# A float32 hybrid decoder trunk on one core: modulation vectors loaded by input tiles and placed anew, the start and the mixer's tail reordered

## What was changed

The matrix of a vector is loaded as four chunks of two input tiles with all 1024 outputs, where it was two output halves of two chunks each, and multiplied 256 columns at a time, where it was 128. A vector's result is turned by two matmuls against `pick`, nine columns out of each 32 of the identity, where it was two transposes. Vectors 8 and 15, 16, 17 have other places: 8 after layer 0's mixer (in place of twelve matmuls on the identity), 15 before and 16 inside layer 1's mixer, 17 after it as before. The requests for the matrices stand behind other units. The prompt's rows are requested first, on the queue of the weights; unit 1 is requested ahead of slices 2 and 3. In the mixer's tail VectorE adds up only tiles 0 and 1, residuals are taken in groups, TensorE sums the rest, the state rows are turned after the variance, and the square root stands ahead of the copy of the rows. The low part of the second up unit after the mixer is made in two halves.

```diff
@@ -80,19 +80,13 @@
-    AFTER = {2: (9, 1), 3: (15, 1), 4: (20, 1), 5: (26, 1), 6: (32, 0), 7: (38, 0), 8: (53, 1), 9: (60, 1),
-             10: (68, 1), 11: (77, 0), 12: (85, 1), 13: (92, 1), 14: (98, 1), 15: (104, 1), 16: (110, 0),
-             17: (122, 0)}
-    FIRST_HALF = {AFTER[a][0]: a for a in AFTER if AFTER[a][1]}
-    ADA_BANK = {a: (6, 7, 6) for a in range(2, VECTORS)}
-    ADA_BANK[17] = (0, 1, 6)
-    LOAD_BEHIND = {2: (5, 6)}
-    for a in range(3, VECTORS):
-        first, apart = AFTER[a - 1]
-        LOAD_BEHIND[a] = (first + 6, first + 6 + apart)
-    LOAD_BEHIND[8], LOAD_BEHIND[17] = (47, 48), (115, 116)
+    AFTER = {2: 9, 3: 15, 4: 20, 5: 26, 9: 57, 10: 65, 12: 85, 13: 93, 14: 101}
+    FIRST_HALF = {AFTER[a]: a for a in AFTER}
+    LOAD_BEHIND = {2: (4, 4), 3: (15, 16), 4: (21, 22), 5: (26, 27), 6: (32, 33), 7: (38, 38), 8: (45, 46),
+                   9: (50, 51), 10: (63, 64), 11: (71, 72), 12: (82, 83), 13: (91, 92), 14: (99, 100), 15: (107, 108),
+                   16: (116, 116), 17: (123, 124)}
     BEHIND = {}
...
@@ -332,7 +329,7 @@
                     sync.wait_ge(ada_used, (a - 1) * CHUNKS + c + 1)
-                    sync.dma_start(ada_raw[:, c], ada_view[a // NMOD, a % NMOD, c // 2, c % 2])\
+                    sync.dma_start(ada_raw[:, c].rearrange("p (k d) -> p k d", d=D), ada_view[a // NMOD, a % NMOD, c])\
                         .then_inc(ada_landed[c], 16)
...
@@ -340,14 +337,16 @@
                     sync.wait_ge(ada_used, i - ADA_SLOTS + 1)
-                sync.dma_start(ada_raw[:, c].rearrange("p k d -> p (k d)").rearrange("p (k d) -> p k d", d=SLICE),
+                sync.dma_start(ada_raw[:, c].rearrange("p (k d) -> p k d", d=SLICE),
                                w_ada[0].rearrange("(k p) d -> p k d", p=P)[:, :, first:first + SLICE])\
+            sync.dma_start(x_rows[:], x_prompt.rearrange("o (a p) d -> p (o a) d", p=P)).then_inc(x_landed, 16)
             for i in range(2 * SLICES):
                 load_slice(i)
-                if i in (1, 3):
-                    load_unit(i // 2)
+                if i == 1:
+                    load_unit(0)
+                    load_unit(1)
             for g in range(2, ALL_UNITS):
...
@@ -495,48 +494,48 @@
-            def ada_part(a, h):
-                b = bank[ADA_BANK[a][h]]
+            def vector_half(a, h):
+                b = bank[6 + a % 2]
+                if h == 0:
+                    if a < 4:
+                        pe.wait_ge(prep_read, 4)
+                        pe.wait_ge(slice_read, 2 * SLICES)
+                    else:
+                        pe.wait_ge(mod_read, a - 3)
+                for c in (2 * h, 2 * h + 1):
+                    pe.wait_ge(ada_landed[c], (a + 1) * 16)
+                    for k in (2 * c, 2 * c + 1):
+                        for g in range(4):
+                            first = k % 2 * D + g * SLICE
+                            mm = pe.matmul(b[32 * g:32 * g + 32, 0:SLICE], cT[:, k, :],
+                                           ada_raw[:, c, first:first + SLICE], start=k == 0, stop=k == DT - 1,
+                                           tile_position=(0, 32 * g))
+                    mm.then_inc(ada_used, 1)
+            def vector_whole(a):
+                vector_half(a, 0)
+                vector_half(a, 1)
+            def vector_turn(a):
+                pe.wait_ge(part_ready, a - 1)
                 if a == 2:
...
+                    pe.wait_ge(pick_ready, 1)
+                b = bank[6 + a % 2]
+                for h in range(HALVES):
+                    mm = pe.matmul(b[:, SLICE + h * 4 * C:SLICE + (h + 1) * 4 * C], part[:, h * P:(h + 1) * P],
+                                   pick[:].rearrange("p g c -> p (g c)"), start=True, stop=True)
+                mm.then_inc(mod_out, 1)
                 if g in FIRST_HALF:
-                    ada_part(FIRST_HALF[g], 0)
+                    vector_half(FIRST_HALF[g], 0)
                 if g - 1 in FIRST_HALF:
-                    ada_part(FIRST_HALF[g - 1], 1)
+                    vector_half(FIRST_HALF[g - 1], 1)
                 if g - 2 in FIRST_HALF:
-                    ada_turns(FIRST_HALF[g - 2])
-            def keep_warm(b, n):
-                for _ in range(n):
-                    pe.matmul(b[:, 0:P], ident[:], ident[:], start=True, stop=True)
+                    vector_turn(FIRST_HALF[g - 2])
...
@@ -597,11 +596,17 @@
                 else:
-                    ready(pe, g0 + 1)
+                    if f:
+                        ready(pe, g0)
+                        pe.wait_ge(half_split, l + 1)
+                    else:
+                        ready(pe, g0 + 1)
                     for k in range(DT):
+                        if f and k == DT // 2:
+                            ready(pe, g0 + 1)
                         products(l, f, k)
                 if vector is not None:
-                    ada_turns(vector)
+                    vector_turn(vector)
                 for n in range(2, UP_UNITS):
...
@@ -671,19 +676,20 @@
                 n, s = l * 3 + 1, l * 14 + 5
-                pe.wait_ge(evicted, n * DT + 6)
+                pe.wait_ge(evicted, n * DT + 5)
                 stat(bank[MEAN], mean_w, zsum[:], True, False)
-                stat(bank[MEAN], mean_w, z[:, 5], False, False)
-                pe.wait_ge(evicted, n * DT + 7)
-                stat(bank[MEAN], mean_w, z[:, 6], False, False)
+                for m in (2, 3, 4):
+                    stat(bank[MEAN], mean_w, z[:, m], False, False)
                 pe.wait_ge(evicted, n * DT + 8)
-                stat(bank[MEAN], mean_w, z[:, 7], False, True).then_inc(mean_out, 1)
-                turn_rows(l)
+                for m in (5, 6, 7):
+                    mm = stat(bank[MEAN], mean_w, z[:, m], False, m == DT - 1)
+                mm.then_inc(mean_out, 1)
                 for m in range(DT):
                 mm.then_inc(var_out, 1)
+                turn_rows(l)
...
@@ -732,18 +738,16 @@
                 gap = vector + 1
-                if l == 0:
-                    ada_part(gap, 0)
-                    ada_part(gap, 1)
+                vector_whole(gap)
                     ready(pe, g0 + i)
-                    if i == 1 and l == 0:
-                        ada_turns(gap)
-                    if i == 2 and l == 0:
+                    if i == 1:
+                        vector_turn(gap)
+                    if i == 2:
                         pe.wait_ge(mod_read, gap - 1)
...
@@ -760,24 +764,17 @@
                 ffn_stats(l, 0)
-                vector = l * NMOD + (S3, SC3)[l]
-                ada_part(vector, 0)
-                ada_part(vector, 1)
+                vector = l * NMOD + S3
+                vector_whole(vector)
                 mixer(l, vector)
                 mixer_stats(l)
-                if l == 0:
-                    keep_warm(bank[6], 12)
-                else:
-                    ada_part(17, 0)
-                    ada_part(17, 1)
-                    pe.wait_ge(part_ready, (VECTORS - 2) * HALVES)
+                vector_whole(l * NMOD + G3)
                 pe.wait_ge(rows_ready, l + 1)
-                up_phase(l, 1, 17 if l else None)
+                up_phase(l, 1, l * NMOD + G3)
                 down_phase(l, 1)
                 if l == 0:
-                    ada_part(11, 0)
-                    ada_part(11, 1)
+                    vector_whole(11)
                     up_phase(1, 0, 11)
...
@@ -793,7 +790,6 @@
             act.dma_start(xs_rows[:], x_sample.rearrange("b o d -> (b o) d")).then_inc(x_landed, 16)
-            act.dma_start(x_rows[:], x_prompt.rearrange("o (a p) d -> p (o a) d", p=P)).then_inc(x_landed, 16)
             act.wait_ge(c_landed, 32)
...
@@ -806,20 +802,14 @@
-            def ada_copy(a, h):
-                act.wait_ge(ada_used, a * CHUNKS + 2 * h + 2)
-                act.activation(part[:, h], bank[ADA_BANK[a][h]][:, 0:P], ACT.Copy).then_inc(part_ready, 1)
-            def ada_copies(a):
-                ada_copy(a, 0)
-                ada_copy(a, 1)
+            def vector_copy(a):
+                act.wait_ge(ada_used, (a + 1) * CHUNKS)
+                act.activation(part[:], bank[6 + a % 2][:, 0:SLICE], ACT.Copy).then_inc(part_ready, 1)
-                if g in FIRST_HALF:
-                    ada_copy(FIRST_HALF[g], 0)
                 if g - 1 in FIRST_HALF:
-                    ada_copy(FIRST_HALF[g - 1], 1)
+                    vector_copy(FIRST_HALF[g - 1])
...
@@ -947,14 +936,12 @@
                     square(sq[:, a:a + 2], z[:, a:a + 2], less_mean, (l * 3 + 1) * DT + a + 2)
+                act.wait_ge(var_out, l * 3 + 2)
+                act.activation(rstd[:], bank[VAR][:, 0:T], ACT.Sqrt, bias=eps[:]).then_inc(std_ready, 1)
                 act.wait_ge(rows_out, l + 1)
                 act.activation(s_rows[0:96], bank[ROWS][0:96, :], ACT.Copy).then_inc(rows_ready, 1)
-                if l:
-                    ada_copies(17)
```

(107 more changed lines are left out.)

## The program it belongs to

```python
# D = 1024, T = 256 prompt rows + 8 samples = 264, D_FF = 2688, DEPTH = 2, float32
def layer(x, c, ...):
    mod = (silu(c) @ w_ada + b_ada).reshape(B, 9, D)       # w_ada: 1024 x 9216 a layer
    s1, sc1, g1, s2, sc2, g2, s3, sc3, g3 = mod
    x = LN(ALPHA*x + 0.5*(1+g1) * swiglu(x*(1+sc1)+s1, ffn1_wgu, ffn1_wdown))
    proj = (x*(1+sc2)+s2) @ w_in
    y_pool = pool_mixer(proj[:, :512])                     # window means, w_pool
    y_lru = rglru(causal_conv(proj[:, 512:1024])) * gelu(proj[:, 1024:])
    x = LN(ALPHA*x + (1+g2) * (concat(y_pool, y_lru) @ w_out))
    x = LN(ALPHA*x + 0.5*(1+g3) * swiglu(x*(1+sc3)+s3, ffn2_wgu, ffn2_wdown))
    # also out: the new pooling, convolution and recurrence states of each layer
```

## Baseline

| what | value |
|---|---|
| time, median of 3 runs | 1059.66 us (1057.15 to 1059.95) |
| profiled execution: its own time, and its span | 1059.47 us, 1057.5 us |
| TensorE matmuls busy | 1005.0 us (95%), 9548 instructions |
| VectorE busy, ScalarE busy | 620.1 us (59%), 455.3 us (43%) |
| mean granted TensorE clock | 0.982 |
| moved by DMA | 234.73 MB, mean 222 GB/s, highest of the 40 slices 319 GB/s |
| matmuls of vectors 2 to 17 (L511), 128 columns each | 2048 records, 61.5 us busy |
| share of the chain of waits on TensorE | 59% |

### One profiled run, no edit

How to read it: one execution, slowest core, us unless ns; L and a number is a source line. 1 busy time by engine, 2 the same in 40 slices (tenths; PEclk the granted TensorE clock), 3 DMA queues, 4 the chain that set the end, 5 groups by cost and what they waited for, 6 DMA issues and landing times.

```text
span 1057.5 us, 21707 instructions
## 1 busy us (share of the span) xinstructions
PE 1005.0 (95%) x9548; PEld 970.7 (92%) x9548; DVE 620.1 (59%) x929; ACT 455.3 (43%) x564; POOL 110.5 (10%) x171
## 2 busy tenths in 40 slices
PE   4798999999999999999999999999998989999996
PEld 2598999998988999999989999999897989999995
DVE  1364554457898664544577554455789756555464
ACT  2243443334484444433344444333448445443342
POOL 1420000000510420000006000000060032000000
PEclk9799999999999999999999999999998989999998
DMA  9978898877549679785956998797861627765521
GB/s 302 288 250 235 252 260 299 306 258 235 213 137 275 184 212 273 230 299 176 315 164 216 241 316 238 254 319 255 274 219 51 190 81 205 198 184 158 184 93 42
DMA packets 283329, 234.73 MB, mean 222 GB/s; under 512 B 7328, under 2 KB 249114, under 8 KB 283219
## 3 DMA queue, kind: packets, MB, share of 16 engines
q1 hardware_dynamic: 281136, 229.70, 70.5%
q0 software_dynamic: 1792, 2.54, 0.9%
q10 hardware_dynamic: 306, 1.12, 0.3%
HBM read 232.06 MB, written 1.78 MB: 221 GB/s over the span
## 4 chain that ended last, share of the span: by engine, by line
PE 59%; DVE 7%; DMA 2%; issue 1%; ACT 1%; SPq 0%; DVEq 0%; ACTq 0%
PE bank L485 18%; PE bank L486 18%; PE bank L487 17%; PE bank L511 3%; PE bank L496 2%; DMA raw<-in_ffn_wgu_dram 2%; ACT w_hi L807 1%; DVE w_lo L1019 1%; DVE rstd L1105 1%; DVE xc L1282 1%; DVE z L1095 0%; DVE z L1083 0%; PE bank L692 0%; DVE sq L1109 0%; DVE x L1453 0%
## 5 line engine op out<-in xcount | busy, mean ns | idle before, releaser
L485 PE MATMUL bank<-m_hi,w_hi 128*128 128x264 f32 x1664 | 480.9, 289 | 22.6 <-DVE m_lo L1126 10.7
L486 PE MATMUL bank<-m_lo,w_hi 128*128 128x264 f32 x1664 | 475.9, 286 | 0.0
L487 PE MATMUL bank<-m_hi,w_lo 128*128 128x264 f32 x1664 | 475.1, 286 | 0.0
L1019 DVE TENSOR_TENSOR w_lo<-raw,w_hi 128x2048 fp32r<-128x2048 f32 (+2 forms) x156 | 337.9, 2166 | 223.3 <-ACT w_hi L807 222.7
L807 ACT ACTIVATE w_hi<-raw 128x2048 fp32r<-128x2048 f32 (+2 forms) x156 | 280.1, 1797 | 186.6 <-PE bank L487 165.9
L485 PEld LDWEIGHTS bank<-m_hi,w_hi 128*128 128x128 f32 x1664 | 317.5, 191 | 28.4 <-issue 18.0
L486 PEld LDWEIGHTS bank<-m_lo,w_hi 128*128 128x128 f32 x1664 | 317.8, 191 | 0.1
L487 PEld LDWEIGHTS bank<-m_hi,w_lo 128*128 128x128 f32 x1664 | 316.4, 190 | 0.0
L485 PE MATMUL bank<-h_hi,w_hi 128*128 128x264 f32 x672 | 193.9, 288 | 0.0
L487 PE MATMUL bank<-h_hi,w_lo 128*128 128x264 f32 x672 | 191.0, 284 | 0.0
L486 PE MATMUL bank<-h_lo,w_hi 128*128 128x264 f32 x672 | 190.8, 284 | 0.0
(11 more groups left out here) (208 smaller groups left out, 542.0 us busy)
## 6 DMA issues: line engine op xcount, KB each, us to landing
raw<-in_ffn_wgu_dram SPq DMA_DIRECT2D x168, 512.0 KB, 5.3
ada_raw<-in_w_ada_dram SPq DMA_DIRECT2D x72, 1024.0 KB, 9.8
raw<-in_ffn_wdown_dram SPq DMA_DIRECT2D x48, 512.0 KB, 3.5
raw<-in_ffn_wdown_dram SPq DMA_DIRECT2D x48, 384.0 KB, 4.5
raw<-in_w_in_dram SPq DMA_DIRECT2D x24, 512.0 KB, 4.7
raw<-in_w_out_dram SPq DMA_DIRECT2D x16, 384.0 KB, 4.3
raw<-in_w_out_dram SPq DMA_DIRECT2D x8, 256.0 KB, 4.5
x_rows<-in_x_prompt_dram ACTq DMA_DIRECT2D x1, 1024.0 KB
```

What stands on the lines that cost most here:

```text
L485: pe.matmul(out, hi, r_hi, start=start, stop=False)
L486: pe.matmul(out, hi, r_lo, start=False, stop=False)
L487: mm = pe.matmul(out, lo, r_hi, start=False, stop=stop)
L1019: dve.tensor_tensor(w_lo[:, g % SLOTS, 0:n], raw[:, g % SLOTS, 0:n], w_hi[:, g % SLOTS, 0:n].bitcast(F32), ALU.subtract).then_inc(lo_split, 1)
```

## Forecast, written ahead of the run

The prediction took TensorE, busy 95% of the span, to bound the kernel. Its terms, 7.5 + 1.5 + 2 + 4.8 + 0.5 + 2 = 18 us less, gave 1042 us, range 1034 to 1052 us.

## On the chip

New time over old: 0.9861, so faster.

The changed kernel took 1044.22 us (median of 4 runs, 1042.97 to 1045.81), the kernel before 1059.16 us beside it: a ratio of 0.9861 (95% interval 0.9846 to 0.9877), or 15 us less. The profiled execution took 1043.07 us, its span is 1040.9 us, against 1057.5 us before.

A forecast was written before the change was run, and what follows sets the result against it.

The forecast's parts named there:

- the start: Kernel start: second unit requested before slices 2 and 3, so TensorE's 3.5 us wait should mostly go; 2 us gained.
- two vectors taken out of the up and down phases: Up and down phases: two of eleven vectors beside weight units go into waits, 2 x 3.7 = 7.5 us gained.
- half as many matmuls, twice as wide: Nine vectors left beside weight units: wider matmuls should trim each by about 0.2 us, 2 us in all.
- layer 0's mixer tail: Tail after layer 0's mixer: about 0.5 us gained, since the vector fills it.
- the clock in layer 1's mixer gap: Layer 1's mixer gap, clock 0.82 over 16 us: a vector fills it and holds the clock, 1.5 us gained.
- layer 1's mixer tail: Tail after layer 1's mixer: ends 3 us earlier, plus about 1.8 us since the clock need not fall; 4.8 us.
- the transfers stay the limit: At the start: transfers still limit after the second unit's earlier request, so the gain was put at 2 us.
- the back-to-back run: Layer 1's tail: mean, variance, turns and vector run without gaps and end near 850.5, 3 us earlier.
- the vector fits into the wait: Layer 0's mixer tail: a vector replaces idle matmuls and fills the tail, which gains about 0.5 us.
- way to a slower kernel: Vectors in waits, 4 MB each: three landing late hold TensorE 8 us each, time near 1067 us; slower: chance 0.04.

## Afterwards

### Why the prediction was right in sum and wrong in its parts

The forecast was 1042 us, 18 us less than before; it became 1044.2, 15 less. That the sum held is luck: the term for the start was 8 us too small, and four of the other five were too large. By the lead over the kernel before, stage by stage in the profiled executions (0.3 us were lost elsewhere):

| step | forecast, us | lead gained, us |
|---|---|---|
| the start | 2 | 10.2 |
| two vectors taken out of the up and down phases | 7.5 | 3.7 + 4.2 |
| half as many matmuls, twice as wide | 2 | 0 |
| layer 0's mixer tail | 0.5 | 4.0 lost |
| the clock in layer 1's mixer gap | 1.5 | 1.0 |
| layer 1's mixer tail | 4.8 | 1.8 |

The main cause of the gain is the start. There TensorE gained 10.2 of the 16.6 us, and with the start alone put back (the prompt's rows, the second unit and vector 2's matrix requested as before) the kernel took 1050.0 us, 5.8 more. The forecast gave the start 2 us because "the transfers stay the limit". That step failed. It counted one wait, 3.5 us for the second unit's low part, and not the 4.1 us that TensorE stood waiting for the prompt's rows; without both, the first unit ends 5.9 us sooner. And it did not ask where the transfers leave the DMA engines idle: from 48 to 58 us they were 41% busy, and vector 2's 4 MB, requested later, then delayed unit 7, so that TensorE waited 3.1 us near 90 us and ran at a clock of 0.57 behind that. With vector 2's request alone put back the kernel took 1050.9 us. By the leads the parts work as a pair: together they are worth 7.5 us of that stage, the rows and the unit without the early request nothing, the request without them 2 us. By the times the request carries nearly all: with the rows and the unit alone put back the kernel took 1045.0 us, 0.8 more, so how much of their 5 us reaches the end is open, and so is what made the other 2.7 us of the start's lead. The Trainium skill, "DMA: Bandwidth & Descriptors", section "Issuing engines are not separate DMA queues", says that transfers begun by different engines end up on the same 16 DMA engines and mix there. The trace fits this: in the kernel before, ScalarE requested the prompt's 1 MB at 2.0 us beside the loads of SyncE, and TensorE had it only at 12.1 us; what counts is how early each is asked for.

Layer 1's mixer tail was forecast to give 4.8 us: an end 3 us earlier, as mean, variance, turned rows and vector run back to back, and 1.8 us of clock. It gave 1.8. The clock after it rose from 0.58 to 1.00, as the forecast said, but the back-to-back run failed: half of vector 17's matrix was requested ahead of unit 124, so the unit came late, ScalarE rounded it before it could make the squares, TensorE idled 2.5 us, and the variance took 5.51 us in place of 3.83. Against that stands the new order, in which ScalarE takes the square root before it copies vector 17, so that root, reciprocal and first tile run beside the vector's matmuls. With that order alone put back the kernel took 1051.9 us, 7.7 more. That is the price of the order in a tail with the late unit and three more sums; it is no gain of that size over the kernel before, whose tail was only 1.8 us longer than the changed one.

The 7.5 us for two vectors taken out of the up and down phases came: vector 15 gave 4.2 us (a lead of 9.8 that grew to 14.0; it was not put back alone), and vector 8 gave 3.7. But vector 8 took 4.0 by the end of layer 0's tail, where the forecast had 0.5 us of gain; with it put beside the up units again the kernel took 1044.2 us, the same as with it moved. The forecast's view that the vector fits into the wait was right for TensorE's own work and left out what its request does: half of its 4 MB stands ahead of unit 46, ScalarE is held by the rounding of that unit until 330.1 us, and the squares come late. TensorE then idled 3.1 us and took 5.51 us for sums that take 3.83. With vectors 8 and 17 requested one unit later the kernel took 1037.9 us, 6.3 less. The forecast had late transfers of vectors as its way to a slower kernel, but looked at the vector and not at the unit behind it.

The 2 us for half as many matmuls of twice the width failed outright: the vectors' matmuls took 61.5 us before and 61.2 after. A vector made in one piece took 3.70 us with 128 records in the one kernel and 3.66 with 64 in the other. The columns are the same; the weight loads fell from 54.3 to 31.7 us busy, but they ran beside the matmuls. The Trainium skill, "TensorE: Matmul & The Clock Gate", section "Part 2: What happens when you issue a matmul", has the time of back-to-back matmuls go by the columns streamed. This trace agrees: the same columns took 61.5 and 61.2 us.

The 1.5 us for the clock in layer 1's mixer gap, which vector 16 now fills, roughly fits: the clock is 1.00 where it was 0.82, and the lead went from 14.0 us ahead of the mixer to 15.0 at its last product. It was not measured alone, and neither were the three more sums of the mean, the grouped residuals, the `pick` matmuls and the low part made in two halves.

### What to carry to other kernels

A transfer moved near a wait acts through the transfers behind it: look at which engine works in order and has the next one in its queue, before counting the engine that the data is for. In a start bound by transfers, list every wait of the bounding engine, look for the stretch in which the DMA engines go idle, and move a later request into it. When two kernels differ in many places, follow one repeated event through both traces; the lead at each step says what each stage was worth, which the total hides. What it costs to put one part back is another number: here one order cost 7.7 us to take away, in a tail that had become only 1.8 us shorter.

### What the runs showed of the hardware

After an idle time of 2.5 us the clock fell in one execution and not in another: the same 16 matmuls of the variance took 5.51 us after 2.51 us of waiting in the changed kernel, at a granted clock of 0.69 over that stretch, which mixes the levels of 1.2 and 2.4 GHz, and 3.83 us after 2.52 us of waiting, at 1.00, with the prompt's rows and the second unit requested as before. In the three tails of these runs with 1.5 us of waiting the sums took 3.83 us. With two such tails this moves a profiled execution by up to 3.4 us between kernels that differ only elsewhere.
